# A decoder layer on eight cores: down-projection weights on GpSimd's DMA queue, an output weight chunk in another buffer, last products term by term

## The chip, the cores and the metric

The kernel runs on 8 cores of one Trainium2 chip (trn2), the same program on each, without communication between them: core c computes every eighth row of the result. The metric is device microseconds of the slowest core. The kernel before takes 375.75 us (median of 3 runs, 375.58 to 376.32).

## What is computed

One decoder layer (depth 1, so only the first mixer of the reference is used) on 1024 tokens of width 1024, float32: a stick-breaking attention of 16 heads of 64, a cross-attention of 4 heads into 256 memory tokens, one output projection over both, and a SwiGLU feed-forward of width 2816.

```python
hn = rms_norm(x, attn_norm[i])
mix, xq = stick_breaking_mixer(hn, sb_w_in[j])
cross = cross_attention(xq, mem, mem_norm[i], w_mem_kv[i], xq_norm[i], xk_norm[i])
x = x + jnp.concatenate([mix, cross], axis=-1) @ w_out[i]
x = x + swiglu(rms_norm(x, ffn_norm[i]), w_gate[i], w_up[i], w_down[i])
# swiglu: (silu(h @ w_gate) * (h @ w_up)) @ w_down
```

## The kernel before

Every large product is made to float32 precision from three products of a rounded type: each operand is split into a high part (`_h`, a rounded copy) and a low part (`_l`, what the rounding lost), and high x high, high x low and low x high are added in PSUM (`three`, line 379). Weights arrive as raw float32 (`_raw`), ScalarE or VectorE makes the high part, VectorE the low part in the raw buffer's place. So each weight passes DMA, ScalarE, VectorE, TensorE.

The engines' programs are written out by hand and meet only by semaphores; each engine takes its list in order. All transfers are issued by SP (SyncE), on one queue, in the order of lines 1118 to 1187. Every core loads all weights.

The stretch that the change touches begins with the last of the eight pairs of attention heads. Its weights (`a_f`, ScalarE, line 710, two groups per pair) are used by `pe_attend` (line 714). The output projection goes over ten chunks `wo` of 128 x 1024 (`pe_out`, line 935, two halves of 512 columns in two banks); chunks 0 to 7 run during the last two pairs, chunk 8 partly in between the two groups of the last attend, chunk 9, which needs the last pair's heads (`o_h` by ScalarE, `o_l` by VectorE, line 737), at the end. The buffer of chunk 9 is that of chunk 3 (`WO_AT`, line 194), so its load waits until four chunks are used (line 1170). The sum with x (`dve_residual`, line 949) is turned (`pe_turn_ffn`) and split into `f_h` and `f_l`.

The feed-forward runs over eleven blocks of 256 hidden columns, b = 0 to 10. Per block, gate and up weights are one 128 x 8 x 512 chunk of 2 MB (`sp_w5`, four quarters of 512 KB, buffers S, hA, V, hB in turn, so `w_raw_S`, `halves_f` or `w_raw_V` in the profile; block 10 lies in V), and the down weights a slab of 1 MB (`dn_raw`, four buffers). In round b of the loop at line 1658, TensorE does the first three of eight steps of block b + 2's gate and up product, the down product of block b (two halves of 512 columns, accumulated over all blocks in two banks), turns the hidden values of block b + 1 (`hm`, line 1028), and does the other five steps. The hidden values need ScalarE's silu, which stands behind the four conversions of block b + 2 in ScalarE's list, and VectorE's `hm` (line 1020), which stands behind the four low products of that block. A block's load waits until the block four before it has been multiplied; a slab's load waits until the slab four before it has been used. On SP's queue, slab b - 1 follows block b (lines 1177 to 1182). At the end VectorE adds each half of 512 columns to x (line 1557), and SP stores it.

Of the kernel before, what the change touches and what calls it, by code (L numbers as in the profile page):

```python
# [14 lines left out]
BANK = 512  # L15
# [6 lines left out]
def trunk(nc, fronta, frontb, xt, xo, xot, memn, memt, wk3, wkv, wq, w512, wout, wdown, out):  # L22
# [31 lines left out]
    with ExitStack() as ctx:  # L54
# [136 lines left out]
        mask_t = at("mask_t", [P, NSC // 2], BF16, XO_AT + 2 * KB)  # L191
        cpt = [at(f"cpt{x}", [P, MT, 2, P], F32, XO_AT + 2 * x * KB) for x in range(XP)]

        WO_AT = {0: V_AT, 1: V_AT + 8 * KB, 2: K_AT, 3: WK_AT, 8: WK_AT + 8 * KB, 9: WK_AT}
        wo_h = {i: at(f"wo_h{i}", [P, 2, BANK], F32R, a) for i, a in WO_AT.items()}
        wo_raw = {i: at(f"wo_raw{i}", [P, 2, BANK], F32, a + 4 * KB) for i, a in WO_AT.items()}
        wo_l = {i: at(f"wo_l{i}", [P, 2, BANK], F32R, a + 4 * KB) for i, a in WO_AT.items()}
# [114 lines left out]
        def done(u):  # L312
            return AT_UNIT[u] + 1
# [400 lines left out]
        def pe_attend(pe, p):  # L714

            wait_misc(pe, ("A", p))
            if p % 4 == 0:
                pe.wait_ge(*read_count(("V", p // 4, NT - 1)))
            v_pair = v_f[p // 4][:, :, p % 4 * P:p % 4 * P + P]
            for g in ORDER:  # L720
                if p == PAIRS - 1 and g == ORDER[-1]:
                    pe_out(pe, OC - 2, (0,))
                pe.wait_ge(s_a, nth(p, g))
                for j in GROUPS[g]:
                    for h in range(2):
# [206 lines left out]
                dve.wait_ge(s_woh, HIGH_BY_SCALAR.index(i) + 1)  # L932
            dve.tensor_tensor(wo_l[i][:, :, :], wo_raw[i][:, :, :], wo_h[i][:, :, :].bitcast(F32), ALU.subtract).then_inc(s_wol, 1)

        def pe_out(pe, i, parts=(0, 1)):
            if i == 0:
                wait_bank(pe, ("O", 1, 0))
            u = [v for v in HEADS if heads_chunk(v) == OUT[i]][0]
            pe.wait_ge(s_mfree, turned(u))
            pe.wait_ge(s_wol, i + 1)  # L940
            for n in parts:
                mm = three(pe, bank(("O", n, 0)), (o_h[:, OUT[i]], o_l[:, OUT[i]]), (wo_h[i][:, n], wo_l[i][:, n]),
                           i == 0, i == OC - 1)
                if i == OC - 1:
                    mm.then_inc(s_unit, 1)
            if i < OC - 1 and 1 in parts:
                mm.then_inc(s_wou, 1)

        def dve_residual(dve, n):
# [90 lines left out]
            dve.tensor_tensor(ht_l[b % 2][:, :, :].rearrange("p c q -> p (c q)"), ps[:, 2 + b % 2, 0:2 * P],  # L1040
                              ht_h[b % 2][:, :, :].rearrange("p c q -> p (c q)").bitcast(F32), ALU.subtract).then_inc(s_htl, 1)

        def sp_down(sp, b):
            if b == 0:
                sp.wait_ge(s_z, NG * PAIRS)
            elif b == 1:
                sp.wait_ge(s_misc, turned(("A", PAIRS - 1)))
            elif b == 2:
                sp.wait_ge(s_unit, done(("O", 1, 0)))
            elif b >= DR:  # L1050
                sp.wait_ge(s_dnu, b - DR + 1)
            sp.dma_start(dn_raw[b % DR][:, :, :], wdown[b]).then_inc(s_dn[b % DR], 16)  # L1052
# [20 lines left out]
        def pe_down(pe, b, n):  # L1073

            cols = slice(n * BANK, (n + 1) * BANK)
            pe.wait_ge(s_htl, b + 1)
            for i in range(2):
                if n == 0:
                    pe.wait_ge(s_dnl, 2 * b + i + 1)
                mm = three(pe, ps[:, n], (ht_h[b % 2][:, i], ht_l[b % 2][:, i]),  # L1080
                           (dn_h[b % DR][:, i, cols], dn_l[b % DR][:, i, cols]),
                           b == 0 and i == 0, b == NF - 1 and i == 1)
            if n == 1 or b == NF - 1:
                mm.then_inc(s_dnu, 1)

        def x_parts(c):
            return [slice(0, BANK), slice(BANK, S)] if c < 2 else [slice(0, S)]
# [30 lines left out]
        @block.sync  # L1118
        def _(sp):
            sp.dma_start(front_a[:, :], fronta).then_inc(s_fr[0], 16)  # L1120
            sp.dma_start(front_b[:, :], frontb).then_inc(s_fr[1], 16)
            for c in range(1, KC):
                sp.dma_start(x_raw[:, c], xt[c - 1]).then_inc(s_x[c], 16)
                if c in (1, 3):
                    sp_w3(sp, c // 2)
            sp_w5(sp, WV0)
            sp.dma_start(xo_nat[:, :], xo).then_inc(s_xo, 16)
            sp.dma_start(xo_raw[:, :, :], xot).then_inc(s_xot, 16)
            for i in range(QR):
                sp_wq(sp, i)  # L1130
            sp.dma_start(mem_nat[1][:, :], memn[1]).then_inc(s_memn[1], 16)

            sp.wait_ge(s_unit, done(("K", FIRST - 1, 0)))
            sp.dma_start(m_raw[:, :, :], memt).then_inc(s_mem, 16)

            sp.wait_ge(s_ln, 3)
            sp.dma_start(mem_nat[0][:, :], memn[0]).then_inc(s_memn[0], 16)
            sp.wait_ge(s_rt, 2)
            sp_w5(sp, WMEM, range(2))
            for i in range(QR, QI):  # L1140
                if i in (KC, KC + 4):
# [12 lines left out]
            for h in range(2):  # L1154
                sp_wk(sp, 7, h)
            for i in range(2):
                sp_wo(sp, i)
            sp.wait_ge(s_unit, done(("K", 7, 1)))
            sp_w5(sp, WF + 1)
            sp.wait_ge(s_unit, done(("K", 6, 0)))  # L1160
            sp_wo(sp, 3)
            sp.wait_ge(s_z, NG * 6)
            sp_wo(sp, 2)
            sp.wait_ge(s_unit, done(("K", 7, 0)))
            for i in (7, 4, 5, 6, 8):
                sp_wo(sp, i)
            sp.wait_ge(s_wou, 2)
            sp.dma_start(x2[:, :], xo).then_inc(s_xr, 16)
            sp_w5(sp, WF + 2)
            sp.wait_ge(s_wou, 4)  # L1170
            sp_wo(sp, 9)
            sp_down(sp, 0)
            sp.wait_ge(s_wou, 6)
            sp_w5(sp, WF + 3)
            for b in range(1, DR):
                sp_down(sp, b)
            for b in range(4, NF):
                sp.wait_ge(s_unit, done(("F", b - 4, 0)))
                sp_w5(sp, WF + b)
                if b > 4:  # L1180
                    sp_down(sp, b - 1)
            sp_down(sp, NF - 1)
            for n in range(2):
                cols = slice(n * BANK, (n + 1) * BANK)
                sp.wait_ge(s_y, n + 1)
                sp.dma_start(out[:, cols], x2[:, cols]).then_inc(s_out, 16)
            sp.wait_ge(s_out, 32)

        @block.gpsimd
        def _(pool):  # L1190
# [22 lines left out]
            for p in range(PAIRS):  # L1213
                if p == 6:
                    pool_wo_high(pool, 7)

        @block.scalar
        def _(act):
# [68 lines left out]
            for p in range(PAIRS):  # L1287
# [34 lines left out]
                    for i in (4, 5):  # L1322
                        act_wo(act, i)
                if last:
                    act_wo(act, 8)
                for g in ORDER:
                    act_weights(act, p, g)
                    if p + 1 in MASKS_BY_SCALAR:
                        act_masks(act, p + 1, g)
                    if p == 6 and g == 1:  # L1330
                        act_wo(act, 6)
                    if last and g == 1:
                        act_wo(act, 9)
                if p == 0:
                    act_mem_keys(act)
                    for h in range(2):
# [48 lines left out]
        def _(dve):  # L1385
# [138 lines left out]
                        low_wo(dve, i)  # L1524
            for i in (8, 9):
                low_wo(dve, i)
            low_w5(dve, WF + 1, 0)
            heads(("A", PAIRS - 1))
            for n in range(2):
                dve_residual(dve, n)  # L1530
            for c in range(KC):
                dve_ffn_low(dve, c)
            for q in range(1, 4):
# [6 lines left out]
            for b in range(NF):  # L1540
# [10 lines left out]
                if b + 1 < NF:  # L1551
                    for i in range(2):
                        low_down(dve, b + 1, i)
            for n in range(2):
                cols = slice(n * BANK, (n + 1) * BANK)
                dve.wait_ge(s_dnu, NF + n)
                dve.tensor_tensor(x2[:, cols], ps[:, n], x2[:, cols], ALU.add).then_inc(s_y, 1)

        @block.tensor
        def _(pe):  # L1560
# [50 lines left out]
            for p in range(PAIRS):  # L1611
# [35 lines left out]
                if p + 1 < PAIRS:  # L1647
                    pe_scores(pe, p + 1)
                pe_attend(pe, p)
            pe_out(pe, OC - 2, (1,))  # L1650
            pe_out(pe, OC - 1)
            for n in range(2):
                pe_turn_ffn(pe, n)
            pe_first_gate_up(pe)
# [3 lines left out]
            for b in range(NF):  # L1658
# [3 lines left out]
                if b + 3 == NF:  # L1662

                    pe_turn_hidden(pe, b + 1)
                    pe_gate_up(pe, b + 2, 3)
                    pe_down(pe, b, 1)
                elif b + 2 == NF:
                    pe_turn_hidden(pe, b + 1)
                    pe_down(pe, b, 1)
                else:  # L1670
                    pe_down(pe, b, 1)
                    if b + 2 < NF:
                        pe_turn_hidden(pe, b + 1)
                        pe_gate_up(pe, b + 2, 3)


INPUTS = ["fronta", "frontb", "xt", "xo", "xot", "memn", "memt", "wk3", "wkv", "wq", "w512", "wout", "wdown"]
# [58 lines left out]
```

## Time and profile before

| | |
|---|---|
| median of the runs | 375.75 us (375.58 to 376.32) |
| the profiled execution | 375.1 us |
| its span, slowest core (3) | 373.3 us; cores 370.8 to 373.3 |
| TensorE matmuls / weight loads | 367.4 us (98%) / 303.1 us (81%) |
| VectorE / ScalarE / GpSimd | 252.1 (68%) / 227.1 (61%) / 11.9 us (3%) |
| read from HBM, a core | 63.46 MB, 171 GB/s over the span |

The profile is of one execution on its slowest core. Busy time of the matmuls counts overlapping ones once; their ends are modelled. A row of the timeline is: start, length, engine, line, operation, output<-input, shapes, count, and in brackets the idle time before it with what ended it. SPq is SP's queue: its rows are the time in which it issues a transfer, not the transfer itself. The time from the issue to the landing stands in the view of the DMA issues.

### The profile page before, as it was taken

To read this page: it belongs to the slowest core of one execution; us is meant where nothing else is said; L and a number is where in the kernel's file an instruction comes from. 1 tells how busy PE (TensorE), PEld (TensorE's weight loads), DVE (VectorE), ACT (ScalarE), POOL (GpSimd) and SP (SyncE) were. 2 spreads that over 40 slices of the span, in tenths; PEclk is the share of its full clock that TensorE was granted. 3 is DMA by queue.
4 is the path that set the end of the run, shared out by engine and by line. 5 is a ranking of instruction groups with operands and counts; after the bars stand their busy time and mean duration, and the time that the engine had idled before them with its cause. 6 is when DMAs were issued, how large, how long until landed. Compare 5 with 4: busy or idle time off the path is not lost.

```text
span 373.3 us, 5118 instructions; the slowest of 8 cores (370.8 to 373.3 us)
## 1 busy us (share of the span) xinstructions
PE 367.4 (98%) x2005; PEld 303.1 (81%) x2005; DVE 252.1 (68%) x393; ACT 227.1 (61%) x349; POOL 11.9 (3%) x18
## 2 busy tenths in 40 slices
PE   8999999999999999999999999999999999999996
PEld 8888888888888888888888887888778788888774
DVE  3698941945698252062062795699889999889874
ACT  4796737544475173074074791889786666777661
POOL 1000100220020000000000000010000000000000
PEclk9999999999999999999999999999999999999999
DMA  7998454533703000010017225786999999999811
GB/s 212 318 302 291 174 170 137 144 117 113 224 0 112 2 0 3 0 58 0 0 59 225 61 109 125 214 261 167 327 333 338 327 288 307 367 286 328 285 50 58
DMA packets 21240, 64.32 MB, mean 172 GB/s; under 512 B 2016, under 2 KB 2016, under 8 KB 19680
## 3 DMA queue, kind: packets, MB, share of 16 engines
q1 hardware_dynamic: 21216, 63.99, 54.6%
q8 instruction: 16, 0.26, 0.3%
q14 instruction: 8, 0.07, 0.1%
HBM read 63.46 MB, written 0.52 MB: 171 GB/s over the span
## 4 chain that ended last, share of the span: by engine, by line
PE 83%; DMA 8%; SPq 5%; DVE 1%; issue 1%; ACT 1%; POOL 0%; POOLq 0%
PE ps L383 59%; DMA w_raw_V<-in_w 5%; SPq L355 4%; DMA wo_raw<-in_wout 3%; PE ps L1580 3%; PE ps L1584 3%; PE ps L1587 3%; PE ps L619 2%; PE ps L726 2%; PE ps L704 2%; PE ps L628 2%; PE ps L1564 1%; PE ps L700 1%; SPq L1052 1%; PE ps L1028 1%
## 5 line engine op out<-in xcount | busy, mean ns | idle before, releaser
L383 PE MATMUL ps<-w_h_S,x_h 128*128 128x512 f32 x128 | 50.2, 393 | 0.0
L383 PE MATMUL ps<-w_h_S,x_l 128*128 128x512 f32 x128 | 49.8, 389 | 0.0
L383 PE MATMUL ps<-w_l_S,x_h 128*128 128x512 f32 x128 | 49.8, 389 | 0.0
L481 DVE TENSOR_TENSOR k_f<-ps,x_bc 128x512 f32<-128x512 f32 x16 | 10.6, 685 | 42.0 <-PE ps L383 42.0
L488 ACT ACTIVATE v_f<-ps,st 128x512 f32<-128x512 f32 x16 | 11.0, 689 | 37.3 <-PE ps L383 35.4
L383 PE MATMUL ps<-x_h,wk_h 128*128 128x512 f32 x80 | 31.8, 397 | 0.1
L383 PE MATMUL ps<-x_l,wk_h 128*128 128x512 f32 x80 | 31.2, 390 | 0.0
L383 PE MATMUL ps<-x_h,wk_l 128*128 128x512 f32 x80 | 31.2, 390 | 0.0
L511 DVE TENSOR_TENSOR wq_l<-wq_raw,wq_h 128x512 fp32r<-128x512 f32 x20 | 15.1, 777 | 22.7 <-ACT wq_h L507 22.5
L383 PEld LDWEIGHTS ps<-w_h_S,x_h 128*128 128x128 f32 x128 | 24.0, 188 | 5.5 <-issue 0.5
L383 PEld LDWEIGHTS ps<-w_h_S,x_l 128*128 128x128 f32 x128 | 24.0, 188 | 5.0
L383 PEld LDWEIGHTS ps<-w_l_S,x_h 128*128 128x128 f32 x128 | 24.0, 188 | 4.8
L1070 DVE TENSOR_TENSOR dn_l<-dn_raw,dn_h 128x1024 fp32r<-128x1024 f32 x22 | 25.9, 1217 | 2.4 <-ACT dn_h L1063 2.4
L383 PE MATMUL ps<-halves_r,f_h 128*128 128x512 f32 x80 | 25.3, 397 | 0.0
L647 DVE SCALAR_TENSOR_TENSOR sp_f<-ps,sp_f 128x480 f32<-128x480 f32 (+1 forms) x16 | 12.1, 754 | 18.6 <-ACT sp_f L642 18.1
L367 DVE TENSOR_TENSOR halves_r<-halves_f,halves_r 128x1024 fp32r<-128x1024 f32 x20 | 23.2, 1219 | 1.6 <-ACT halves_r L361 1.6
L367 DVE TENSOR_TENSOR w_l_S<-w_raw_S,w_h_S 128x1024 fp32r<-128x1024 f32 x20 | 23.4, 1218 | 0.9 <-ACT w_h_S L361 0.9
L634 ACT ACTIVATE sp_f<-ps 128x480 f32<-128x480 f32 (+1 forms) x16 | 10.3, 643 | 21.3 <-PE ps L619 21.3
L710 ACT ACTIVATE a_f<-ps 128x480 f32<-128x480 f32 (+1 forms) x16 | 10.3, 646 | 20.2 <-PE ps L700 19.7
L361 ACT ACTIVATE w_h_S<-w_raw_S 128x1024 fp32r<-128x1024 f32 x20 | 19.9, 1050 | 2.3 <-DMA w_raw_S<-in_w 2.3
L1063 ACT ACTIVATE dn_h<-dn_raw 128x1024 fp32r<-128x1024 f32 x18 | 18.1, 1056 | 2.9 <-DMA dn_raw<-in_wdown 2.9
L361 ACT ACTIVATE halves_r<-halves_f 128x1024 fp32r<-128x1024 f32 x20 | 19.7, 1050 | 0.0
(236 smaller groups left out, 859.8 us busy)
## 6 DMA issues: line engine op xcount, KB each, us to landing
dn_raw<-in_wdown SPq DMA_DIRECT2D x11, 1024.0 KB, 17.9
w_raw_S<-in_w SPq DMA_DIRECT2D x20, 512.0 KB, 10.8
halves_f<-in_w SPq DMA_DIRECT2D x20, 512.0 KB, 13.2
w_raw_V<-in_w SPq DMA_DIRECT2D x12, 512.0 KB, 15.0
wq_raw<-in_wq SPq DMA_DIRECT2D x20, 256.0 KB, 3.3
x_raw<-in_xt SPq DMA_DIRECT2D x7, 512.0 KB, 14.6
wo_raw<-in_wout SPq DMA_DIRECT2D x6, 512.0 KB, 6.4
wk_raw<-in_wkv SPq DMA_DIRECT2D x10, 256.0 KB, 2.9
```

The costliest lines, as they stand in the source:

```text
L355: sp.dma_start(w5_raw[n][:, w5_chunks(i, q)], w512[i][:, 2 * q:2 * q + 2]).then_inc(s_w5[n][q], 16)
L361: act.activation(w5_h[n][:, cs], w5_raw[n][:, cs], ACT.Copy).then_inc(s_w5h, 1)
L367: eng.tensor_tensor(w5_l[n][:, cs], w5_raw[n][:, cs], w5_h[n][:, cs].bitcast(F32), ALU.subtract).then_inc(w5_low_count(i, q)[0], 1)
L383: mm = pe.matmul(dst, a, b, start=first and i == 0, stop=last and i == 2, skip_group_check=skip)
L488: act.activation(v_f[hv][:, t], bank(u), ACT.Copy, scale=r_tok[:, t:t + 1]).then_inc(s_vfree, 1)
L511: dve.tensor_tensor(wq_l[i % QR][:, :], wq_raw[i % QR][:, :], wq_h[i % QR][:, :].bitcast(F32), ALU.subtract).then_inc(s_wql, 1)
L647: dve.scalar_tensor_tensor(group(sp_f, g), z_group(g), 0.0, group(sp_f, g), ALU.max, ALU.add).then_inc(s_sp, 1)
L1063: act.activation(dn_h[b % DR][:, i], dn_raw[b % DR][:, i], ACT.Copy).then_inc(s_dnh, 1)
L1070: dve.tensor_tensor(dn_l[b % DR][:, i], dn_raw[b % DR][:, i], dn_h[b % DR][:, i].bitcast(F32), ALU.subtract).then_inc(s_dnl, 1)
L1580: pe.matmul(bank(("K", p, half)), w3_h[:, c, p * P:(p + 1) * P], x_h[:, c, cols], start=c == 0, stop=False)
L1584: pe.matmul(bank(("K", p, half)), w3_l[:, c, p * P:(p + 1) * P], x_h[:, c, cols], start=False, stop=False)
L1587: mm = pe.matmul(bank(("K", p, half)), w3_h[:, c, p * P:(p + 1) * P], x_l[:, c, cols], start=False, stop=c == KC - 1)
```

## The change

Five edits. The slabs of the down-projection are issued by GpSimd (`load_down`, with `pool`), all eleven in one list behind its other work, and SP's list keeps the gate and up blocks alone; the wait of slab 2 is now for the use of chunk 8, that of slab 3 for the end of the output projection. Chunk 9 of the output weights lies in the place of `cpt` (XO_AT); SP issues its load right behind chunk 8, after a wait for the cross-attention's last product, and ScalarE converts it before the last pair's weights. The last products of the output projection are put in order term by term: one term of chunk 8's first half between the groups of the last attend, four more terms after it, then chunk 9's first half, chunk 8's last term, chunk 9's second half. VectorE's low product of block 1's first quarter moves behind the residual. The last block's second half of the down product is done as two quarters of 256 columns in two banks of their own, each with its own add and store; the other columns are added and stored before.

```diff
-        WO_AT = {0: V_AT, 1: V_AT + 8 * KB, 2: K_AT, 3: WK_AT, 8: WK_AT + 8 * KB, 9: WK_AT}
+        WO_AT = {0: V_AT, 1: V_AT + 8 * KB, 2: K_AT, 3: WK_AT, 8: WK_AT + 8 * KB, 9: XO_AT}
...
-                    pe_out(pe, OC - 2, (0,))
+                    pe_out(pe, OC - 2, (0,), (0,))
...
-        def sp_down(sp, b):
+        def load_down(sp, b):
             if b == 0:
                 sp.wait_ge(s_z, NG * PAIRS)
             elif b == 1:
                 sp.wait_ge(s_misc, turned(("A", PAIRS - 1)))
             elif b == 2:
+                sp.wait_ge(s_wou, OC - 1)
+            elif b == 3:
                 sp.wait_ge(s_unit, done(("O", 1, 0)))
             elif b >= DR:
                 sp.wait_ge(s_dnu, b - DR + 1)
...
+        LAST_BANKS = [("F", NF - 4, 0), ("F", NF - 3, 0)]
+        QUARTER = BANK // 2
...
+        def pe_last_down(pe, q):
+
+            b = NF - 1
+            if q == 0:
+                pe.wait_ge(s_hm, b)
+            for i in range(2):
+                mm = three(pe, bank(LAST_BANKS[q])[:, 0:QUARTER], (ht_h[b % 2][:, i], ht_l[b % 2][:, i]),
+                           (dn_h[b % DR][:, i, last_quarter(q)], dn_l[b % DR][:, i, last_quarter(q)]), i == 0, i == 1)
+            mm.then_inc(s_dnu, 1)
...
             for i in (7, 4, 5, 6, 8):
                 sp_wo(sp, i)
+            sp.wait_ge(s_misc, turned(("CA", 1)))
+            sp_wo(sp, 9)
             sp.wait_ge(s_wou, 2)
             sp.dma_start(x2[:, :], xo).then_inc(s_xr, 16)
             sp_w5(sp, WF + 2)
-            sp.wait_ge(s_wou, 4)
-            sp_wo(sp, 9)
-            sp_down(sp, 0)
             sp.wait_ge(s_wou, 6)
             sp_w5(sp, WF + 3)
-            for b in range(1, DR):
-                sp_down(sp, b)
             for b in range(4, NF):
                 sp.wait_ge(s_unit, done(("F", b - 4, 0)))
                 sp_w5(sp, WF + b)
-                if b > 4:
-                    sp_down(sp, b - 1)
-            sp_down(sp, NF - 1)
...
         def _(pool):
...
+            pool.wait_ge(s_wou, 3)
+            for b in range(NF):
+                load_down(pool, b)
...
                 if last:
-                    act_wo(act, 8)
+                    for i in (8, 9):
+                        act_wo(act, i)
...
-                    if last and g == 1:
-                        act_wo(act, 9)
...
-            low_w5(dve, WF + 1, 0)
             heads(("A", PAIRS - 1))
             for n in range(2):
                 dve_residual(dve, n)
+            low_w5(dve, WF + 1, 0)
...
-            pe_out(pe, OC - 2, (1,))
-            pe_out(pe, OC - 1)
+            pe_out(pe, OC - 2, (0,), (1, 2))
+            pe_out(pe, OC - 2, (1,), (0, 1))
+            pe_out(pe, OC - 1, (0,))
+            pe_out(pe, OC - 2, (1,), (2,))
+            pe_out(pe, OC - 1, (1,))
```

## Rows read from the trace of the kernel before

**Rows 1.** Spans of the cores and mean granted clock.

```profile
core 0: 372.7 us, clock 0.998
...
core 3: 373.3 us, clock 1.000
```

**Rows 2.** TensorE's waits, core 3: us in total, times, longest.

```profile
PE ps L1028 <- DVE hm L1020: 0.5, 1, 0.5
PE ps L383 <- DVE w_l_V L367: 0.4, 1, 0.4
```

**Rows 3.** Chain that ended last, in order of time: start, us, what.

```profile
325.75 3.62 SPq L355
...
336.54 19.57 DMA w_raw_V<-in_w
...
358.38 0.49 DVE hm L1020
...
359.35 6.17 PE ps L383 x27
```

**Rows 4.** Busy time by stretches, core 3; last columns: clock, DMA share, GB/s.

```profile
300.00:320.00 20.00, 20.00 (x92) 16.48 (x91) 18.17 (x20) 15.55 (x20) 0.00 (x0) 1.00 0.99 299
320.00:340.00 20.00, 20.00 (x92) 16.49 (x91) 18.61 (x19) 16.04 (x21) 0.00 (x0) 1.00 1.00 334
...
350.00:362.00 12.00, 11.11 (x51) 8.54 (x50) 10.27 (x10) 8.23 (x11) 0.00 (x0) 1.00 0.34 136
```

**Rows 5.** DMA issues from 325.75, 336.54, 337.78, 342.33; last column: us to landing.

```profile
halves_f<-in_w SPq DMA_DIRECT2D x1, 512.0 KB, 19.8
...
w_raw_V<-in_w SPq DMA_DIRECT2D x1, 512.0 KB, 19.6
...
dn_raw<-in_wdown SPq DMA_DIRECT2D x1, 1024.0 KB, 20.8
...
dn_raw<-in_wdown SPq DMA_DIRECT2D x1, 1024.0 KB, 18.8
```

**Rows 6.** Timeline of SP's queue: issue start, us, line, transfer.

```profile
257.08 1.22 SPq L916 DMA_DIRECT2D wo_raw<-in_wout  x1
...
329.41 4.37 SPq L1052 DMA_DIRECT2D dn_raw<-in_wdown  x1
...
337.78 4.88 SPq L1052 DMA_DIRECT2D dn_raw<-in_wdown  x2
```

**Rows 7.** Timeline of ScalarE, block 10's first quarter.

```profile
352.32 1.06 ACT L361 ACTIVATE w_h_V<-w_raw_V 128x1024 fp32r<-128x1024 f32 x1 [0.97 <-DMA w_raw_V<-in_w]
```

**Rows 8.** Timeline, all engines, end of the last attend and output projection.

```profile
267.34 0.57 ACT L710 ACTIVATE a_f<-ps 128x480 f32<-128x480 f32 x1 [1.10 <-PE ps L700]
...
268.62 1.06 ACT L922 ACTIVATE wo_h<-wo_raw 128x1024 fp32r<-128x1024 f32 x1 [0.70 <-DMA wo_raw<-in_wout]
...
269.58 0.71 ACT L710 ACTIVATE a_f<-ps 128x672 f32<-128x672 f32 x1
...
270.35 0.80 PE L726 MATMUL ps<-a_f,v_f 128*64 128x96 f32 x12 [0.16 <-ACT a_f L710]
270.85 1.22 DVE L367 TENSOR_TENSOR halves_r<-halves_f,halves_r 128x1024 fp32r<-128x1024 f32 x1
...
271.99 0.28 DVE L737 TENSOR_TENSOR o_l<-ps,o_h 128x128 fp32r<-128x128 f32 x1
...
272.32 0.50 PE L383 MATMUL ps<-wo_h,o_h 128*128 128x512 f32 x1 [0.29 <-DVE o_l L737]
```

**Rows 9.** Timeline: 336-column matmuls, a 128x256 operation, the last add.

```profile
243.66 0.77 PE L704 MATMUL ps<-sp_hl,neg_tri 128*128 128x336 f32 x4
...
244.27 0.47 PE L704 MATMUL ps<-tt_h,neg_ones 128*128 128x336 f32 x2
...
366.58 0.42 DVE L1040 TENSOR_TENSOR ht_l<-ps,ht_h 128x256 fp32r<-128x256 f32 x1
...
370.14 0.69 DVE L1557 TENSOR_TENSOR x<-ps,x 128x512 f32<-128x512 f32 x1 [0.69 <-PE ps L383]
```

More of the change, by code:

```diff
@@ L933, in low_wo, with pe_out @@
             dve.tensor_tensor(wo_l[i][:, :, :], wo_raw[i][:, :, :], wo_h[i][:, :, :].bitcast(F32), ALU.subtract).then_inc(s_wol, 1)
-        def pe_out(pe, i, parts=(0, 1)):
+        def pe_out(pe, i, parts=(0, 1), terms=(0, 1, 2)):
             if i == 0:
@@ L941, in pe_out @@
             for n in parts:
-                mm = three(pe, bank(("O", n, 0)), (o_h[:, OUT[i]], o_l[:, OUT[i]]), (wo_h[i][:, n], wo_l[i][:, n]),
-                           i == 0, i == OC - 1)
-                if i == OC - 1:
+                for k in terms:
+                    heads = (o_h, o_h, o_l)[k][:, OUT[i]]
+                    w = (wo_h, wo_l, wo_h)[k][i][:, n]
+                    mm = pe.matmul(bank(("O", n, 0)), heads, w, start=i == 0 and k == 0, stop=i == OC - 1 and k == 2)
+                if i == OC - 1 and 2 in terms:
                     mm.then_inc(s_unit, 1)
-            if i < OC - 1 and 1 in parts:
+            if i < OC - 1 and 1 in parts and 2 in terms:
                 mm.then_inc(s_wou, 1)
@@ L1081, in pe_down, with last_quarter, dve_last_add @@
                            (dn_h[b % DR][:, i, cols], dn_l[b % DR][:, i, cols]),
-                           b == 0 and i == 0, b == NF - 1 and i == 1)
+                           b == 0 and i == 0, b == NF - 1 - n and i == 1)
             if n == 1 or b == NF - 1:
                 mm.then_inc(s_dnu, 1)
+        LAST_BANKS = [("F", NF - 4, 0), ("F", NF - 3, 0)]
+        QUARTER = BANK // 2
+        def last_quarter(q):
+            return slice(BANK + q * QUARTER, BANK + (q + 1) * QUARTER)
+        def pe_last_down(pe, q):
[6 more added lines that the diff above has]
+            mm.then_inc(s_dnu, 1)
+        def dve_last_add(dve, cols, src, used):
+            dve.wait_ge(s_dnu, used)
+            dve.tensor_tensor(x2[:, cols], src, x2[:, cols], ALU.add).then_inc(s_y, 1)
         def x_parts(c):
@@ L1179, in _ @@
                 sp_w5(sp, WF + b)
-                if b > 4:
-                    sp_down(sp, b - 1)
-            sp_down(sp, NF - 1)
-            for n in range(2):
-                cols = slice(n * BANK, (n + 1) * BANK)
-                sp.wait_ge(s_y, n + 1)
+            for n, cols in enumerate((slice(0, BANK), last_quarter(0), last_quarter(1))):
+                sp.wait_ge(s_y, n + 2)
                 sp.dma_start(out[:, cols], x2[:, cols]).then_inc(s_out, 16)
-            sp.wait_ge(s_out, 32)
+            sp.wait_ge(s_out, 48)
         @block.gpsimd
@@ L1553, in _ @@
                         low_down(dve, b + 1, i)
[L1554 to L1557, printed above, removed]
+            dve_last_add(dve, slice(BANK, D), ps[:, 1], NF - 1)
+            dve_last_add(dve, slice(0, BANK), ps[:, 0], NF)
+            dve.wait_ge(s_y, 1)
+            for q in range(2):
+                dve_last_add(dve, last_quarter(q), bank(LAST_BANKS[q])[:, 0:QUARTER], NF + 1 + q)
         @block.tensor
@@ L1669, in _ @@
                     pe_down(pe, b, 1)
+                elif b + 1 == NF:
+                    for q in range(2):
+                        pe_last_down(pe, q)
                 else:
                     pe_down(pe, b, 1)
-                    if b + 2 < NF:
-                        pe_turn_hidden(pe, b + 1)
-                        pe_gate_up(pe, b + 2, 3)
+                    pe_turn_hidden(pe, b + 1)
+                    pe_gate_up(pe, b + 2, 3)
 INPUTS = ["fronta", "frontb", "xt", "xo", "xot", "memn", "memt", "wk3", "wkv", "wq", "w512", "wout", "wdown"]
```

## The prediction

> **What bounds the kernel now.** I read the spans of the cores first [rows 1]: the clock is at full speed, the slowest core is core 3 with 373.3 us, core 0 follows with 372.7. TensorE's waits on core 3 come next [rows 2]: in the whole feed-forward stage only two, 0.5 us for `hm` and 0.4 us for `w_l_V`. So TensorE looks like the bound, but the chain that ended last [rows 3] says what those two small waits hang on: a transfer of 19.57 us for the last quarter of the eleventh feed-forward block (block 10 below; its buffer is `w_raw_V`), then ScalarE and VectorE, then `hm` at 358.38 and the matmuls that follow without a stop. The table by stretches [rows 4] shows why a half-megabyte transfer takes that long: the sixteen DMA engines are busy 0.99 to 1.00 of the time at 299 and 334 GB/s, and only after 350 does the share fall to 0.34. The transfers are first in, first out and some 19 us behind. Four landings follow from issue plus time to landing [rows 3, 5, 6]: the last quarter of block 9 at 325.75 + 19.8 = 345.6, that of block 10 at 336.54 + 19.6 = 356.1, down-projection slab 9 at 337.78 + 20.8 = 358.6, and slab 10 at 342.33 + 18.8 = 361.1 (its issue is the second of a pair, 0.33 us long and ending at 342.66).
>
> The first quarter of block 10 landed as ScalarE took it up, at 352.3 [rows 7], so quarters come (356.1 - 352.3) / 3 = 1.27 us apart, and a slab of 1 MB costs 2.5 us, as the two last landings also show. On core 3 the end is therefore fixed by the DMA engines through block 10, not by TensorE's own work.
>
> **The out-projection: wo 9 in another buffer, terms split, low product moved.** Now wo 9 is issued at 257.08 [rows 6], behind block 2's 2 MB; ScalarE waits 0.70 us for it and converts it at 268.62, and the second half of the last pair's weights starts only at 269.58, so TensorE's attend starts at 270.35 [rows 8]. In the change the transfer follows wo 8; the wait it gets is over when SP reaches it, and ScalarE's conversion moves ahead of 267.34, where the engine was idle 1.10 us and the conversion needs 1.06: hidden, with nothing to spare. The second weights can then start right after the first group's matmuls, about 268.6, and end at 269.3. With one matmul instead of three in between, the attend starts near 269.6: 0.75 us earlier. VectorE's `halves_r` product at 270.85 (1.22 us) held `o_l` back to 271.99, and TensorE waited 0.29 us [rows 8]; the product now stands behind the residual and four matmuls cover the heads' way, so the 0.29 goes too. Sum 0.75 to 1.04 us of TensorE, 0.9 taken for one refill of the pipeline. The moved product delays the eight `f_l` by its 1.22 us; they are used after sixteen matmuls of the first block, 3.7 us at 0.229 us each [rows 3], which hide it; without that cover it would give back the 1.22.
>
> On core 3 the 0.9 us is not gained: TensorE only arrives earlier at the same late block 10. Nor do the engines gain: wo 9's half megabyte leaves a place late in a full queue and takes one early in it.
>
> **The slabs on GpSimd's queue.** Removed from SP: eleven issues, of which one held SP 4.37 us because the queue was full [rows 6], and their waits. So block 10's four issues, which now follow at 329.41 + 4.37 = 333.8, come some four microseconds earlier. Added on GpSimd: eleven issues and their waits. GpSimd has no compute left in these stretches [rows 4], and behind each wait stand only the next slabs. The trace of before has no DMA from GpSimd; one issue of SP lasts 0.33 us free and 4.37 us blocked [rows 6]; these are the bounds, and the free one is nearer, as this queue is never full. A slab would have to come 19 us late before anybody missed it, so either costs nothing.
>
> What counts is the order. In one queue block 10 is served before slabs 9 and 10. In two queues an engine has both before it. If it serves them in turn, slab 9 (issued at the latest near 337) and slab 10 (342) go through in about 5 us each at half the engine, both well before 356, and block 10 comes last. The bytes are the same and the engines were full, so the last byte still lands at 361.1, now as block 10's: 5.0 us later than 356.1. From there to the turned `hm` it is 2.8 us (356.1 to 358.38 + 0.49 = 358.9), TensorE was already waiting at that point, and everything behind it shifts by 5.0 us. That is the lower price. The upper: block 9's last quarter is then four quarters earlier, 361.1 - 4 x 1.27 = 356.0; with 2.8 us to its turn, 30 matmuls of 6.17 / 27 = 0.229 us [rows 3] and the transposes, the next turn stands at 365.8 instead of 358.9: 6.9 us. I take 5.0, since slab 10 waits for TensorE, which is itself delayed, and may miss block 9. A better fill of the engines would lower both: at 334 GB/s throughout, the stretch that ran at 299 [rows 4] would have been 2.1 us shorter.
>
> The row shows one full queue, and cannot show how two share. The Trainium skill, page "DMA: Bandwidth & Descriptors", section on queues, rings and completion order, says that each DMA engine goes round between the queues that have work, packet by packet; by that the slabs pass block 10, and the sum is the one above.
>
> **The tail.** The last 512 columns are done as two times 256. VectorE's last add falls from 0.69 us to that of a 128x256 operation, 0.42 [rows 9]: -0.27. Six matmuls of 0.229 us become twelve: at half each the same 1.37 us, at the pace of the 336-column ones ((244.27 - 243.66) / 4 = 0.153 us) 1.84 us, +0.47. Between -0.27 and +0.2; 256 columns lie below the 336 and above the half, so -0.1. The third store is issued while the last matmuls run.
>
> **Sum.** Core 3: 373.3 + 5.0 - 0.1 = 378.2, with 1.8 us outside the span as in the profiled run (375.1) 380.0. The median of the runs, 375.75, is 0.65 above that run; I add the change to the median: 375.75 + 4.9 = 380.6. Upper 375.75 + 6.9 + 0.2 = 382.9, lower 375.75 + 4.9 - 2.1 = 378.5.
>
> **First rival, faster: the slabs do not pass.** Per block 2 MB of feed-forward and 1 MB of slab are wanted. If GpSimd's queue gets no more than a third of each engine, slabs wait as long as now and block 10 lands as early or, as its issue comes sooner and slab 8 falls behind it, up to 2.5 us earlier. It decides from there: below a third this case, above it the forecast. Then both waits on core 3 (0.9) go, and the 0.9 of the out-projection and 0.1 of the tail are gained: core 3 reaches 371.4, core 0 at 372.7 - 1.0 = 371.7 is slowest, 1.6 us less than 373.3: 374.1, range 373 to 375. For it speak the blocked issue on the chain [rows 6] and that an engine fed from two queues might also come nearer to its 334 GB/s; against it that nothing in the trace holds a second queue to a third.
>
> **Second, same: nothing changes at the bound.** If the engines serve strictly by age, block 10 lands at 356.1 again and core 3 gains only the tail: 375.6. The Trainium skill, page "Trainium Kernel Development and Optimization", key constraints, says that DMAs of several issuing engines interleave on the same sixteen engines, and that only issue time is saved; taken alone that is this case. Against it: landing by age needs one queue.
>
> **Third, small: the conversion comes too early.** If wo 9's conversion overruns its 1.10 us gap on ScalarE, the first weights slip by it. At worst its whole 1.06 us minus the 0.75 saved: 0.3 us, inside each case's range.
>
> **How the numbers follow.** Forecast (slabs pass block 10) 0.52, time 380.6, its own range 378.5 to 382.9. Faster 0.38, 374.1. Same 0.10, 375.6. Two tenths of a per cent, 0.75 us, is about what a measurement here can tell from no change. As cases of both signs hold much of the chance, the range goes from 373.2 to 382.9.
>
> **What would show it.** Right: block 10's and 9's last quarters land near 361 and 356 on core 3, slabs land within 3 to 8 us of their issue instead of 19, ScalarE waits for `w_raw_V`, TensorE waits several microseconds in blocks 8 to 10, and cores with a smaller backlog suffer less. Wrong: slabs still take over 12 us to land, or the stretches to 350 move clearly more than 334 GB/s. The out-projection's step holds if the last attend starts near 269.6 and its wait for `o_l` is gone; the tail's if the last add takes 0.42 us.

## The result, and the profile after

The changed kernel takes 381.62 us (median) where the kernel before took 375.66 in the same comparison; the ratio is 1.0146 (95% interval 1.0122 to 1.0170), so it is slower by about 5.5 us. Runs in which a die runs at a lower clock for long are left out of every ratio here, but not of the median 381.62; the others of the changed kernel took 380.55 to 381.76. The profiled execution took 380.55 us. The core spans, against [rows 1]:

```profile
core 0: 376.0 us, clock 1.000
core 1: 378.8 us, clock 0.991
...
core 3: 372.0 us, clock 1.000
...
core 5: 378.4 us, clock 0.995
```

The slowest core is now core 1, and core 3, on whose rows the prediction was worked out, is among the fastest. The two longest, cores 1 and 5, are those with a clock below 1.000; cores 0 and 2 (376.0 and 376.5) are long at full clock. On core 3 the last quarters of blocks 9 and 10 come as early as before, not at 356 and 361 as forecast. ScalarE takes them up at:

```profile
345.74 1.06 ACT L361 ACTIVATE halves_r<-halves_f 128x1024 fp32r<-128x1024 f32 x1 [0.59 <-DMA halves_f<-in_w]
...
355.46 1.06 ACT L361 ACTIVATE w_h_V<-w_raw_V 128x1024 fp32r<-128x1024 f32 x1 [0.19 <-DMA w_raw_V<-in_w]
```

TensorE's waits on core 1, the view of [rows 2] (us in total, times, longest), have one that matters:

```profile
PE ps L1031 <- DVE hm L1023: 4.6, 2, 4.1
```

The timeline of the same core around it, where [rows 7] stood before (start, us, engine, line, operation, count, idle time before it and what ended that):

```profile
352.90 1.06 ACT L361 ACTIVATE halves_r<-halves_f 128x1024 fp32r<-128x1024 f32 x1 [5.08 <-DMA halves_f<-in_w]
353.86 0.46 ACT L1017 ACTIVATE sg<-ps,st 128x256 f32<-128x256 f32 x1
...
355.13 0.48 DVE L1023 SCALAR_TENSOR_TENSOR hm<-ps,st,sg 128x256 f32<-128x256 f32 x1
...
355.66 0.69 PE L1031 MATMUL ps<-ident,hm 128*128 128x128 f32 x2 [4.10 <-DVE hm L1023]
356.00 1.20 PE L383 MATMUL ps<-halves_r,f_h 128*128 128x512 f32 x2
...
357.43 1.05 PE L383 MATMUL ps<-halves_r,f_h 128*128 128x512 f32 x2
...
358.70 1.05 PE L383 MATMUL ps<-halves_r,f_h 128*128 128x512 f32 x2
...
360.73 0.39 PE L383 MATMUL ps<-halves_r,f_l 128*128 128x512 f32 x1
```

ScalarE was idle 5.08 us for a transfer: the last quarter of block 9. Only behind its conversion come the gate function of block 8, `hm`, and the turn of block 8's hidden, for which TensorE waited 4.10 us. Then a second loss follows. From 357.43 to 358.70 three matmuls start, 0.42 us apart; [rows 3] had 0.229. The eleven from 356.00 to 360.73 take 4.73 us where eleven times 0.229 is 2.52: another 2.2 us.

The stretches of core 1, the view of [rows 4] (the last columns are the granted clock, the DMA share, GB/s):

```profile
346.00:352.00 6.00, 5.00 (x21) 3.86 (x21) 2.86 (x3) 1.49 (x2) 0.00 (x0) 1.00 0.85 278
352.00:358.00 6.00, 2.34 (x7) 1.95 (x8) 4.01 (x5) 4.93 (x7) 0.00 (x0) 0.65 0.27 112
358.00:362.00 4.00, 4.00 (x14) 3.18 (x13) 4.00 (x5) 2.71 (x4) 0.00 (x0) 0.68 0.00 0
```

The granted clock is 0.65 and 0.68 from 352 to 362, a mix of full speed (2.4 GHz) and half (1.2 GHz). What TensorE did before is the 4.10 us wait. The transfers of core 1 that were issued or moved from 314 to 346 (queues: packets, MB, share of the sixteen engines; issues: KB each, median us to landing):

```profile
DMA packets 3201, 10.48 MB, mean 327 GB/s; under 512 B 265, under 2 KB 265, under 8 KB 2720
...
q1 hardware_dynamic: 2656, 6.53, 63.7%
q0 software_dynamic: 544, 3.93, 36.0%
...
dn_raw<-in_wdown POOLq DMA_DIRECT2D x4, 1024.0 KB, 10.7
...
halves_f<-in_w SPq DMA_DIRECT2D x4, 512.0 KB, 23.5
```

The rate is about what it was (327 GB/s; 334 in [rows 4]), but a slab lands 10.7 us after its issue where [rows 5] had 18.8 to 20.8, and block 9's quarters take 23.5 instead of some 20.

What a slab does in that time is seen best on slab 4, issued at 291.71 when nothing else was left in GpSimd's queue. First the 4.00 us from its issue, then the next 4.00 us:

```profile
q1 hardware_dynamic: 563, 1.11, 97.6%
q0 software_dynamic: 1, 0.01, 0.5%
...
dn_raw<-in_wdown POOLq DMA_DIRECT2D x1, 1024.0 KB, 10.0
```

```profile
q0 software_dynamic: 120, 0.94, 59.1%
q1 hardware_dynamic: 272, 0.55, 40.5%
```

For some 4 us almost none of it moves; then it takes 0.94 of the 1.49 MB that the core moves, 0.63 of the whole.

The out-projection on core 1, answering to [rows 8], from the matmuls ahead of the last weights to the first gate-up:

```profile
267.30 0.78 PE L704 MATMUL ps<-sp_hl,neg_tri 128*128 128x336 f32 x4
267.50 0.57 ACT L710 ACTIVATE a_f<-ps 128x480 f32<-128x480 f32 x1 [0.16 <-PE ps L700]
...
269.80 0.80 PE L726 MATMUL ps<-a_f,v_f 128*64 128x96 f32 x12
...
270.95 0.29 DVE L737 TENSOR_TENSOR o_l<-ps,o_h 128x128 fp32r<-128x128 f32 x1 [0.72 <-ACT o_h L732]
...
274.50 0.48 PE L1004 MATMUL ps<-w_h_S,f_h 128*128 128x512 f32 x1
```

And the two ends of the same stretch on core 3 of the kernel before:

```profile
267.14 0.78 PE L704 MATMUL ps<-sp_hl,neg_tri 128*128 128x336 f32 x4
...
275.18 0.47 PE L1001 MATMUL ps<-w_h_S,f_h 128*128 128x512 f32 x1
```

It took 8.04 us there and takes 7.20 on core 1 now. But the first turn of the hidden values behind it now waits, on every core. Core 3, before and after:

```profile
283.56 0.44 PE L1028 MATMUL ps<-ident,hm 128*128 128x128 f32 x2
```

```profile
282.96 0.44 PE L1031 MATMUL ps<-ident,hm 128*128 128x128 f32 x2 [0.50 <-DVE hm L1023]
```

The tail, answering to [rows 9]:

```profile
374.61 0.28 PE L383 MATMUL ps<-dn_h,ht_h 128*128 128x256 f32 x1
...
375.92 0.28 PE L383 MATMUL ps<-dn_h,ht_l 128*128 128x256 f32 x1
...
376.24 0.42 DVE L1109 TENSOR_TENSOR x<-ps,x 128x256 f32<-128x256 f32 x1 [0.22 <-PE ps L383]
```

### The profile page after: what moved, and what is told of

The parts are those of the page before. It is cut to its first block, busy times and chain, and to the rows that moved or that the text cites. A ratio compares the mean times of both kernels' runs of the same rounds, so it can differ in the third digit from the quotient of the medians.

```text
span 378.8 us, 5138 instructions; the slowest of 8 cores (372.0 to 378.8 us)
## 1 busy us (share of the span) xinstructions
PE 369.4 (98%) x2011; PEld 306.2 (81%) x2011; DVE 252.9 (67%) x395; ACT 227.4 (60%) x349; POOL 18.1 (5%) x29
## 4 chain that ended last, share of the span: by engine, by line
PE 87%; DMA 7%; DVE 3%; SPq 1%; issue 0%; ACT 0%; POOL 0%; POOLq 0%
PE ps L383 59%; DMA halves_f<-in_w 7%; PE ps L946 4%; PE ps L1601 3%; PE ps L1605 3%; PE ps L1608 3%; PE ps L726 3%; PE ps L704 3%; PE ps L619 3%; PE ps L628 2%; PE ps L700 2%; PE ps L1585 2%; SPq L355 1%; DVE halves_r L367 1%; PE ps L1031 1%; DVE f_l L981 1%
## 5 line engine op out<-in xcount | busy, mean ns | idle before, releaser
L367 DVE TENSOR_TENSOR halves_r<-halves_f,halves_r 128x1024 fp32r<-128x1024 f32 x20 | 23.5, 1220 | 7.2 <-ACT halves_r L361 7.2
L383 PE MATMUL ps<-halves_r,f_h 128*128 128x512 f32 x80 | 27.0, 420 | 0.7 <-DVE halves_r L367 0.7
L367 DVE TENSOR_TENSOR w_l_S<-w_raw_S,w_h_S 128x1024 fp32r<-128x1024 f32 x20 | 23.5, 1219 | 1.8 <-ACT w_h_S L361 1.8
L710 ACT ACTIVATE a_f<-ps 128x480 f32<-128x480 f32 (+1 forms) x16 | 10.4, 648 | 19.9 <-PE ps L700 18.8
L383 PEld LDWEIGHTS ps<-halves_r,f_h 128*128 128x128 f32 x80 | 15.6, 202 | 4.4 <-issue 1.4
```

The source lines that it names most:

```text
L367: eng.tensor_tensor(w5_l[n][:, cs], w5_raw[n][:, cs], w5_h[n][:, cs].bitcast(F32), ALU.subtract).then_inc(w5_low_count(i, q)[0], 1)
L383: mm = pe.matmul(dst, a, b, start=first and i == 0, stop=last and i == 2, skip_group_check=skip)
```

## The experiments

My theory was that the loss is the order of the loads, since slabs that no one needs yet pass the gate and up blocks that are needed next. Rivals: GpSimd's queue itself, the other edits, and, for the size, the clock.

**The slabs back on SyncE's queue, all else as changed.**

```diff
             sp_w5(sp, WF + 2)
+            sp.wait_ge(s_wou, 3)
+            load_down(sp, 0)
             sp.wait_ge(s_wou, 6)
             sp_w5(sp, WF + 3)
+            for b in range(1, DR):
+                load_down(sp, b)
...
-            for b in range(NF):
-                load_down(pool, b)
```

> The changed kernel with the slabs of the down-projection back on SyncE's queue, at the places that they had before; the new buffer of the tenth chunk, the terms one by one and the split tail stay. Theory (the whole loss is order: the last two slabs pass gate-up blocks 9 and 10 in the DMA engines): blocks 9 and 10 land as before on core 1 (last quarters near 343.6 and 354.0), the wait of 4.1 us for the turn of block 8 and the half-rate clock behind it are gone, and the time is 375.0 us (374.6 to 375.6), 0.3 to 0.8 us under the kernel before by the out-projection and the tail. Rival (the other edits cost something, by the weights moved forward or a later gate-up weight): 377 us or more.

Ratio to the kernel before 0.998 (0.9954 to 1.0006). Repeated beside a later experiment:

> The changed kernel with the slabs back on SyncE's queue once more, beside the version with slab 8 moved. Theory (out-projection and tail are worth what their steps gave, less what the loads take back): a ratio of 0.997 to 0.9995 again. Rival (the first interval was chance): 1.000 or more.

Ratio 0.999 (0.9968 to 1.0012). The whole loss is gone, and what the other edits bring is not above what a measurement can tell from nothing. On core 1 block 9's last quarter is taken up at 347.60 instead of 352.90 (though not near 343.6, as I had expected), the clock stays at 1.000, and the longest wait of the feed-forward stage is this one:

```profile
347.60 1.06 ACT L361 ACTIVATE halves_r<-halves_f 128x1024 fp32r<-128x1024 f32 x1 [0.94 <-DMA halves_f<-in_w]
...
356.63 0.47 PE L383 MATMUL ps<-w_h_V,f_h 128*128 128x512 f32 x1 [1.40 <-DVE w_l_V L367]
```

**The slabs on GpSimd's queue alone, in the kernel before.**

```diff
-            sp_down(sp, 0)
...
+            pool.wait_ge(s_wou, 4)
+            for b in range(NF):
+                sp_down(pool, b)
```

> The kernel before with one edit: the eleven slabs are issued by GpSimd's queue, the first once four chunks of the output weights are used. Theory (order alone): the whole loss and a little more, since the small gains of the other edits are missing: 381.3 us (380 to 383), a wait of 2 to 5 us of the turn of the hidden in rounds 7 or 8 on the slowest core. Rival (slab issue is harmless by itself, and it is the earlier first gate-up or the moved low product that brings the stall): within 1 us of the kernel before, 375 to 376.5.

Ratio 1.0248 (1.0210 to 1.0285): worse than the whole change by 1%, which neither theory had. Its core 3 shows a wait that the changed kernel does not have:

```profile
PE ps L726 <- ACT a_f L710: 5.7, 1, 5.7
PE ps L1028 <- DVE hm L1020: 2.5, 2, 1.9
```

```profile
274.00 1.06 ACT L922 ACTIVATE wo_h<-wo_raw 128x1024 fp32r<-128x1024 f32 x1 [6.24 <-DMA wo_raw<-in_wout]
```

ScalarE stood 6.24 us before the conversion of chunk nine, which landed near 274.0 instead of 268.6 [rows 8]: slab 0, issued by GpSimd 3.8 us after it, took engine time from it and from the block ahead of it.

**The same, but the first slab only after chunk nine has landed.**

```diff
             pool.wait_ge(s_wou, 4)
+            pool.wait_ge(s_wo[9], 16)
```

> The kernel before with the slabs on GpSimd's queue as in the experiment with the slabs alone (386.2 us), but GpSimd issues the first of them only when chunk nine of the output weights has landed. Theory (that experiment lost more than the whole change because the first slab passes chunk nine, whose conversion holds up ScalarE and so the last weights of attention: waits of 5.7 and 2.6 us of the attend on cores 3 and 2): those waits go, chunk nine lands near 268.6 again, and the time falls by 3 to 5 us to 381.5 to 383, the rest being the slabs that pass blocks 7 to 10. Rival (the extra loss is something else, as the later low product or chance among cores): it stays at 385 or more.

Ratio 1.0166 (1.0136 to 1.0196). The wait for the weights is gone but for tenths of a microsecond (the first line is the conversion on core 6, which waits for nothing), and what is left is the waits for `hm`. The changed kernel, which loads chunk nine earlier, issues slab 0 at 260.25 on core 1 and has no such wait either.

```profile
269.00 1.06 ACT L922 ACTIVATE wo_h<-wo_raw 128x1024 fp32r<-128x1024 f32 x1
...
339.36 0.69 PE L1028 MATMUL ps<-ident,hm 128*128 128x128 f32 x2 [4.18 <-DVE hm L1020]
```

**Slabs 9 and 10 on SyncE, behind block 10.**

```diff
                 sp_w5(sp, WF + b)
+            for b in (NF - 2, NF - 1):
+                load_down(sp, b)
...
-            for b in range(NF):
+            for b in range(NF - 2):
                 load_down(pool, b)
```

> The changed kernel, but slabs 9 and 10 are issued by SyncE behind the last quarter of gate-up block 10, on semaphores of their own; slabs 0 to 8 stay on GpSimd's queue. Theory (what costs is that the last two slabs, 2.1 MB, pass the two last gate-up blocks): block 9's last quarter lands some 5 us earlier than in the changed kernel (352.87 on core 1), near 348, the wait of 4.1 us shrinks below 1 us, no half-rate clock, 375 to 376.5 us. Rival (slabs 7 and 8, which also land in 11 us where SyncE's loads need 20 and more, or the second queue itself, do it): 378 us or more, with the wait for the turn still there.

Ratio 1.0069 (1.0034 to 1.0103): about half of the loss goes, half stays. The wait moved forward. On core 2, the slowest of the profiled execution, block 7's last quarter, issued at 308.05, took this long to land:

```profile
halves_f<-in_w SPq DMA_DIRECT2D x1, 512.0 KB, 26.6
```

```profile
337.39 0.69 PE L1032 MATMUL ps<-ident,hm 128*128 128x128 f32 x2 [2.72 <-DVE hm L1024]
```

So it is not the last two slabs alone that cost, as the prediction had it: the earlier ones also take the place of blocks behind which they would have stood.

**All slabs on GpSimd, but from slab 4 on each held until half of the next block has landed (slab 10 until all of block 10 has).**

```diff
             for b in range(NF):
+                if b >= DR:
+                    i, q = (b + 1, 1) if b < NF - 1 else (b, 3)
+                    pool.wait_ge(s_w5[W5[WF + i]][q], w5_use(WF + i, q))
                 load_down(pool, b)
```

> The changed kernel, but GpSimd issues slab b (4 to 9) only when the second quarter of gate-up block b+1 has landed, and slab 10 when block 10's last quarter has; so all slabs still go through its queue, about in the order of SyncE's single queue. Theory (order, not the queue): the gate-up blocks land as before and the loss goes: 375 to 376.5 us; the price may be a late slab, since slab 10 is issued at 354 at the earliest and lands 3 to 5 us after that, near 358 to 359, as in the kernel before. Rival (the cost is GpSimd's queue: its descriptors or its issue): 379 us or more, with TensorE waiting although the blocks of gate and up land no later than before.

Ratio 1.0024 (1.0000 to 1.0048). With the order roughly restored, the same queue and the same issues cost at most 0.5%, where the change cost 1.5%. The queue itself is not the main cause. What remains would fit the half of each block that is still passed, which no run shows by itself; on core 2 the longest wait is for block 8.

```profile
339.74 0.47 PE L383 MATMUL ps<-w_h_S,f_h 128*128 128x512 f32 x1 [2.18 <-DVE w_l_S L367]
```

**Filling the wait with matmuls.**

```diff
                     pe_down(pe, b, 1)
+                    if b == 7:
+                        for _ in range(14):
+                            pe.matmul(bank(("F", b - 1, 0)), f_h[:, 0], w5_h[W5[WF + b + 2]][:, 0], start=True, stop=True)
                     pe_turn_hidden(pe, b + 1)
```

> The changed kernel with fourteen extra 512-column matmuls on TensorE ahead of the turn of block 8's hidden, written to a bank of PSUM that is free then; their result is not used. They fill some 3.2 us of the wait that core 1 showed there (4.1 us). Theory (some 2 us of the loss are the matmuls behind the wait at half rate): TensorE is busy through the wait, the granted clock stays at 1.00 after it, and the slowest cores gain 1.5 to 2.5 us: 378 to 379.5 us; cores without a wait lose up to 3.2 us, which their slack of 3 us and more takes up. Rival (the wait alone is the loss and the clock comes back by itself as soon, or the stalls of other rounds decide): 380.5 us or more, since the extra matmuls cost what they fill.

Ratio 1.0194 (1.0159 to 1.0229): the gain that the theory gave (378 to 379.5 us) did not come. It does not settle the question of the clock, because in the profiled execution the long waits came in another round, ahead of the filler, as on core 5:

```profile
337.81 0.69 PE L1031 MATMUL ps<-ident,hm 128*128 128x128 f32 x2 [3.97 <-DVE hm L1023]
```

**A pause against the same time in matmuls.** So the clock was tried in the kernel before, at a point where all loads have landed.

```diff
+            pool.wait_ge(s_unit, done(("F", NF - 1, 0)))
+            for k in range(4):
+                if k:
+                    pool.wait_ge(s_pause, k)
+                pool.memset(junk[:, :], 0.0).then_inc(s_pause, 1)
...
                     pe_gate_up(pe, b + 2, 3)
+                    pe.wait_ge(s_pause, 4)
                     pe_down(pe, b, 1)
```

> The kernel before with one pause of TensorE where no load is left to wait for: ahead of the last six matmuls of round 8's down-projection (364.0 on core 3) it waits for four memsets of 128x1024 on GpSimd, about 4 us. Theory (a stretch of that length without matmuls is followed by matmuls at the lower clock, as the 4.1 us wait on core 1 of the changed kernel was): the pause of 4 us plus 2 to 2.5 us, 381.5 to 382.5 us; matmuls behind the pause start 0.43 us apart for some microseconds. Rival (the clock in the changed kernel fell for another reason, as the traffic of the DMA engines): the pause alone, 379.5 to 380.3 us, spacing 0.23 us behind it.

and, in place of the pause:

```diff
                     pe_gate_up(pe, b + 2, 3)
+                    for _ in range(17):
+                        pe.matmul(bank(("F", b - 1, 0)), f_h[:, 0], w5_h[W5[WF + b + 2]][:, 0], start=True, stop=True)
                     pe_down(pe, b, 1)
```

> The kernel before with seventeen extra 512-column matmuls at the same place as the pause (17 times 0.2275 is 3.9 us), their result not used. Both theories: the granted clock stays at 1.00 and the time grows by about 3.9 us to 379.5 to 380.3 us; what the pause costs beyond this is the share of the clock.

The pause: 1.0165 (1.0121 to 1.0210). The matmuls: 1.0124 (1.0084 to 1.0163). The difference, 0.4% or 1.5 us, has the expected sign, but the intervals overlap, so the traces have to show it. Stretches of core 1, first with the pause, then with the matmuls:

```profile
364.00:368.00 4.00, 0.20 (x1) 0.20 (x2) 2.85 (x3) 2.11 (x3) 3.58 (x4) 1.00 0.00 0
368.00:372.00 4.00, 4.00 (x11) 3.12 (x11) 0.00 (x0) 0.00 (x0) 0.00 (x0) 0.57 0.02 4
```

```profile
368.00:372.00 4.00, 4.00 (x19) 3.13 (x18) 1.12 (x2) 0.39 (x1) 0.00 (x0) 1.00 0.00 0
```

and matmuls behind the pause:

```profile
367.81 0.50 PE L384 MATMUL ps<-dn_h,ht_h 128*128 128x512 f32 x1 [4.10 <-POOL junk L1221]
...
369.23 0.63 PE L384 MATMUL ps<-dn_l,ht_h 128*128 128x512 f32 x1
369.66 0.63 PE L384 MATMUL ps<-dn_h,ht_l 128*128 128x512 f32 x1
...
371.78 0.40 PE L384 MATMUL ps<-dn_l,ht_h 128*128 128x512 f32 x1
```

A wait of the same 4.10 us, with the DMA engines idle, is followed by matmuls 0.43 us apart and a clock of 0.57; without the pause it is 1.00. The ten starts from 367.81 to 371.78 take 3.97 us instead of 2.29: 1.7 us. So the clock falls behind such a wait without any traffic of the transfers.

**The tail alone, and the out-projection alone (slabs on SyncE in both).** The edits are those of the change, one group each.

> The kernel before with the split tail alone (last half of the down-projection in two quarters, three stores). Theory: the last addition is 0.42 us where it was 0.69 and the last store is somewhat smaller, 0.2 to 0.5 us in all, so a ratio of 0.9985 to 0.9995. Rival (the shorter matmuls or a third store cost as much): a ratio of 1.000 or more.

> The kernel before with the edits of the out-projection alone (tenth chunk in a buffer of its own and loaded before the residual, products term by term, low product moved behind the residual); the slabs stay on SyncE. Theory (the end is set by the loads): the first gate-up starts some 0.67 us earlier, and the waits for blocks 9 and 10 grow by nearly as much on the cores with a backlog, so a gain of 0 to 0.4 us, a ratio of 0.999 to 1.000. Rival (TensorE bounds the slowest core): 0.6 to 0.9 us, a ratio of 0.9976 to 0.9985.

The tail alone is as good as not measured: a single run counts, 376.35 us. The out-projection alone: 0.9995 (0.9973 to 1.0017), which fits the theory, but the interval also holds the rival's 0.9976 to 0.9985.

**Slab 8 between the quarters of block 10.** In the kernel with the slabs on SyncE the last wait, 1.40 us above, stands behind the conversion of slab 8, which is used three chunks later than the quarter that waits.

```diff
+                if b == NF - 1:
+                    sp_w5(sp, WF + b, range(2))
+                    load_down(sp, b - 2)
+                    sp_w5(sp, WF + b, range(2, 4))
+                else:
+                    sp_w5(sp, WF + b)
...
+                if b == NF - 4:
+                    for q in range(2):
+                        act_w5(act, WF + b + 3, q)
+                elif DN_BY_DVE <= b + 1 < NF:
                     for i in range(2):
                         act_down(act, b + 1, i)
```

(VectorE's products and the gate function of block 9 are moved in the same way.)

> The changed kernel with all slabs on SyncE, and with the load of slab 8 put between the second and the third quarter of gate-up block 10, its conversions moved to match (the first two quarters of block 10 are converted ahead of slab 8, the gate function of block 9 ahead of the other two). Theory (on cores with a backlog the last wait is that for block 10's first quarter, 1.4 us on core 1 of the kernel with the slabs on SyncE, and slab 8 is not needed until three chunks later): the wait goes but for some 0.4 us, and the slowest core gains 0.7 to 1.5 us: a ratio to the kernel before of 0.994 to 0.997. Rival (the wait moves to slab 8 or to the last two quarters): 0.998 or more, with a wait of TensorE for slab 8's low part or for block 10's third quarter.

Ratio 0.9932 (0.9900 to 0.9965): faster than the kernel before, and than the changed one; the runs behind the ratio took 373.8 to 374.8 us. Measured beside it, the same kernel without this move had 0.999, so the move itself is worth some 0.6%. On seven cores no wait of over 0.2 us is left behind 290 us; on core 1 the wait is now for slab 8, as the rival had it, but smaller:

```profile
357.38 0.47 PE L383 MATMUL ps<-dn_h,ht_h 128*128 128x512 f32 x1 [0.93 <-DVE dn_l L1075]
```

## Why the prediction was right, and where its sum was not

**The bound and the direction: right.** The load order sets the end, and slabs that go through a second queue pass the gate and up blocks. With the slabs back in the one queue no loss is left, with the order restored on GpSimd's queue it is 0.2%. The Trainium skill, page "DMA: Bandwidth & Descriptors", section on queues, rings and completion order, on which the forecast leaned, is borne out in its direction: the engines serve both queues.

**The core on which I summed: wrong.** On core 3 the forecast did not come true. Its blocks 9 and 10 landed as before, it waited 0.3 and 0.6 us there, and its span fell from 373.3 to 372.0. The row that I built on was one execution's: there core 3 still had 1.63 MB to move behind 350 us, and now 0.76. Its engines are now busy 0.93 of the time from 250 to 260, where it was 0.65, so on this core I was also wrong that the engines gain nothing. The loss came on other cores, so that the total lies near 380.6 is in part luck.

**The time of a slab: mis-sized.** I had 3 to 8 us to landing, from "about 5 us each at half the engine". It is 10.7, between the 8 that I called right and the 12 that I called wrong. The term that I left out is the start: slab 4 moved 0.01 MB in the 4 us after its issue and 0.94 MB in the next 4. Why it starts so late, no run shows. While it moves it has more than the half that I gave it, 0.63 of the bytes. GpSimd's packets, as the profile counts them, are the larger: 3.93 MB / 544 = 7.2 KB against 6.53 MB / 2656 = 2.5 KB. By the turns of one packet each that the Trainium skill, page "DMA: Bandwidth & Descriptors", section on queues, rings and completion order, describes, larger packets should bring a queue more than half. The trace agrees, with 0.63.

**The first rival's point of decision: held.** Below a third of each engine slabs would not pass, above it they would. From 314 to 346 GpSimd's queue had 36.0% of the engines' time, with only one slab asked for in each round, and well over half while a slab moved. So the forecast applied, and not the rival.

**Which block is late: the wrong end of the two.** I took block 10's lateness, 5.0 us, because slab 10 might miss block 9, and gave block 9's, 6.9 us, as the upper price. Core 1 waited for block 9: slab 10, issued at 342.46, did pass it, its last quarter landed at 352.9, slab 10 beside it, and block 10, last in the queue, then came in time. The turn of block 8 waited 4.1 us. In the experiment with the last two slabs on SyncE it was block 7. The passing is not an event of the last two slabs alone.

**A term that was missing: the clock.** The half-rate matmuls behind the wait, 2.2 us on core 1, stood in no line of the sum. Wait and clock together are 4.1 + 2.2 = 6.3 us; core 1 is 6.8 us longer than core 3, which waited 0.8 us in that stretch. So 380.6 came close with a wait taken 0.9 us too long, on another core, and a clock not taken at all.

**"A better fill of the engines" (the lower end): no.** From 300 to 350 core 1 moved 15.97 MB, and 15.82 before.

**The out-projection: right in size on core 3, but given back.** There I had 0.9 us and 269.6 for the last attend. From the `L704` group on, the first gate-up comes after 8.04 us on core 3 before and after 7.23 now (274.03 - 266.80), 0.8 us less; the attend after 3.21 and now 2.52, 0.7 less. On core 1 it is at 269.80. But on the other seven cores the stretch took 7.3 to 7.8 us before, and now takes 7.2 on all: core 3 was the worst case. TensorE no longer waits for `o_l`, and the conversion of chunk nine is hidden (0.16 us idle behind it).

The term that I put at nothing is the moved low product. Sixteen matmuls cover the `f_l` that it delays, but not `hm`: on core 3 VectorE now works without a gap from that product, at 273.48, to the first `hm`, at 282.43, and every core then waits 0.50 us. From the `L704` group to this turn it is 16.42 us on core 3 before and 16.16 now; on the others 15.7 to 16.2 before and 16.1 to 16.2 now. So four cores lose 0.4 us, three keep their time and core 3 gains 0.3. No run moves the product alone. The edit alone, 0.9995, therefore does not tell whether the loads took the saving, as I argued, or this wait did.

I also missed the tie to the slabs: with chunk nine loaded late, slab 0 passed that too, for 5.7 us on one core of that experiment.

**The issue: free, as said.** 0.53 us on GpSimd (0.70 for the first), between the two bounds. The second rival, nothing changes, is out, and with it the reading of the Trainium skill, page "Trainium Kernel Development and Optimization", key constraints, that several issuing engines only save issue time: here they also changed which load is served first, for 1.5%.

**The tail: as said in the trace, and a little better.** The last add is 0.42; the 256-column matmuls start (375.92 - 374.61) / 11 = 0.119 us apart, near the lower bound of half of 0.229, so the step is some -0.2 us where I had -0.1. Its own ratio is open.

**Cores with a smaller backlog suffer less: right.** Cores 3, 4, 6 and 7 end at 372.0 to 373.1; behind 350 us they had 0.76 to 1.00 MB left to move, the four long ones 1.16 to 1.73. In part this is the waits themselves, which delay later issues. Which cores are long differs from execution to execution; why, no run here shows.

## What to carry to other kernels

Where the transfer engines are full and a backlog stands behind them, the order of one queue is the schedule: a second queue lets whatever is issued there pass the backlog, wanted or not. Look for the loads that are needed late and put them behind those that are needed early, in the same queue; moving one slab by two quarters brought some 0.6% here, where moving all of them to a free queue lost 1.5%. And follow a moved instruction to everything behind it on its engine: the low product was hidden for `f_l` and still cost 0.5 us at `hm`. Price a wait of several microseconds on TensorE with the half-rate matmuls that follow it.

## What the runs showed of the hardware that I had not expected

The granted clock after a wait. 4.1 us without matmuls were followed by matmuls at half rate for some 4 us, with loads (core 1 of the changed kernel) or without (the pause). Behind 3.24 us (core 5 of the changed kernel) and 2.18 us (core 2 with the order kept) it was 0.57 over the next 4 us. Single waits of 1.4 to 1.9 us (core 1 with the slabs on SyncE, cores 0 and 2 of the changed kernel) left it at 1.00.

And GpSimd's queue beside a queue of SyncE that was never empty: a slab of 1 MB moved almost nothing in the 4 us after its issue, then had 0.63 of the bytes, and landed after 10.0 us.
